# Attention products in four groups, softmax steps over two chunks at a time

### What is the reference?

```python
# A: sliding window of two chunks of 64, 8 query heads, 2 key heads, a sink per head
logits = einsum('bnqhgd,bnkhd->bnhgqk', qc, kc) * HEAD_DIM ** -0.5
logits = where(valid, logits, NEG_INF)
m = maximum(max(logits, -1, keepdims=True), sink)
p = exp(logits - m)
probs = p / (sum(p, -1, keepdims=True) + exp(sink - m))
out = einsum('bnhgqk,bnkhd->bnqhgd', probs, vc)
# B: u * (W_s layer_norm(v) + b) over blocks of 128 positions, (u, v) = split(gelu(z))
# C: 4 heads of cross-attention into 256 memory tokens
logits = einsum('bshd,bmhd->bhsm', q, k) * HEAD_DIM ** -0.5
out = einsum('bhsm,bmhd->bshd', softmax(logits, -1), v)
# merge
gates = sigmoid(h @ w_gate + b_gate).reshape(b, s, 3, D)
merged = gates[:, :, 0] * p_a + gates[:, :, 1] * p_b + gates[:, :, 2] * p_m
```

### What does the change do?

The products of attention are put together: all scores of branch A ahead of gate strip 5, all scores of branch C ahead of strip 12, all value products of branch A ahead of strip 13, those of branch C with the spatial gating's ahead of strip 20. Transposes stand ahead of strips 10, 11, 17 and 18, each over two chunks or one token tile, and are written over the scores that they come from. Row maximum, exponentials and normalisation of branch A are done for two chunks in one slot. There are now two scores areas (banks 2, 3 and 4, 5), two tiles for the transposed probabilities (the second is `z_raw`), two banks for the results, and columns of their own in `st` for each unit. The steps of the GELU, the memory's statistics and its evictions are moved to other slots, and the column offsets of the small constants shift by four.

```diff
+        turned_to = [probsT[:], z_raw[:]]
...
-        scores = PS[:, 1024:2048].rearrange("p (c k) -> p c k", k=256)
+        scores = [PS[:, 1024 * (1 + j):1024 * (2 + j)] for j in range(2)]
...
-            def swa_scores(n):
-                if n == 0:
-                    pe.wait_ge(sig["k_ready"], 1)
-                    pe.wait_ge(sig["q_ready"], 1)
-                for c in (0, 2, 1, 3):
-                    kv, pair = c // 2, c % 2
-                    rows = slice(CH * kv, CH * kv + CH)
-                    q = q_rope[rows, n, pair * P:(pair + 1) * P]
-                    last = pe.matmul(scores[:, c, 0:P], q, k_rot[rows, n * CH:n * CH + P], start=True, stop=True)
-                last.then_inc(sig["scored"], 1)
-            def swa_turn(n):
-                pe.wait_ge(sig["p_ready"], (n + 1))
-                for c in range(4):
-                    last = turn(bank(4)[:, c * P:(c + 1) * P], probs[n % 2][:, c * P:(c + 1) * P])
+            def swa_scores():
+                pe.wait_ge(sig["k_ready"], 1)
+                pe.wait_ge(sig["q_ready"], 1)
+                pe.wait_ge(sig["mem_evicted"], 2)
+                for two in range(2):
+                    for n in (2 * two, 2 * two + 1):
+                        for pair in range(2):
+                            for kv in range(2):
+                                rows = slice(CH * kv, CH * kv + CH)
+                                q = q_rope[rows, n, pair * P:(pair + 1) * P]
+                                o = 512 * kv + 256 * (n % 2) + P * pair
+                                last = pe.matmul(scores[two][:, o:o + P], q, k_rot[rows, n * CH:n * CH + P], start=True, stop=True)
+                    last.then_inc(sig["scored"], 1)
+            def swa_turn(two):
+                pe.wait_ge(sig["exp_done"], 18)
+                pe.wait_ge(sig["p_ready"], two + 1)
+                for n in range(2):
+                    for kv in range(2):
+                        for pair in range(2):
+                            o = 512 * kv + 256 * n + P * pair
+                            last = turn(scores[two][:, 512 * n + 256 * kv + P * pair:512 * n + 256 * kv + P * pair + P],
+                                        probs[two][:, o:o + P])
                 last.then_inc(sig["turned"], 1)
+            def swa_pv():
+                pe.wait_ge(sig["probsT_copied"], 2)
+                pe.wait_ge(sig["v_copied"], 1)
+                pe.wait_ge(sig["mem_rstd_ready"], 1)
+                pe.wait_ge(sig["mem_evicted"], 4)
+                for n in range(NCH):
+                    for kv in range(2):
+                        o = 512 * (n % 2) + 256 * kv
+                        last = pe.matmul(bank(6 + n // 2)[CH * kv:CH * kv + CH, 256 * (n % 2):256 * (n % 2) + 256],
+                                         v_tok[:, n * P + CH * kv:n * P + CH * kv + CH],
+                                         turned_to[n // 2][:, o:o + 256], start=True, stop=True)
+                    if n % 2:
+                        last.then_inc(sig["pv_done"], 1)
             def sgu():
                 pe.wait_ge(sig["ln_ready"], NT)
                 pe.wait_ge(sig["setup"], 2)
-                pe.wait_ge(sig["v_copied"], 1)
+                pe.wait_ge(sig["o_ready"], 1)
...
+            def mem_scores():
+                pe.wait_ge(sig["act_evicted"], 7)
+                pe.wait_ge(sig["probsT_copied"], 2)
+                pe.wait_ge(sig["mem_evicted"], 4)
+                for t in range(NT):
+                    for h in range(4):
+                        rows, o = slice(CH * (h % 2), CH * (h % 2) + CH), place(h) * MEM
+                        last = pe.matmul(scores[t][:, o:o + MEM], qm[rows, (h // 2) * T + t * P:(h // 2) * T + (t + 1) * P],
+                                         KM[rows, (h // 2) * MEM:(h // 2 + 1) * MEM], start=True, stop=True)
+                    last.then_inc(sig["scored"], 1)
             def mem_turn(t):
+                pe.wait_ge(sig["p_ready"], 2 + t + 1)
                 for j in range(4 * MT):
+                    last = turn(scores[t][:, j * P:(j + 1) * P], probs[t][:, j * P:(j + 1) * P])
                 last.then_inc(sig["turned"], 1)
+            def mem_pv():
+                pe.wait_ge(sig["probsT_copied"], 4)
+                pe.wait_ge(sig["o_ready"], 2)
+                for t in range(NT):
+                    for h in range(4):
+                        o0 = CH * (h % 2)
+                        for mt in range(MT):
+                            j = place(h) * MT + mt
+                            last = pe.matmul(bank(7)[o0:o0 + CH, 256 * t + (h // 2) * P:256 * t + (h // 2 + 1) * P],
+                                             VM[:, mt * 256 + h * CH:mt * 256 + (h + 1) * CH],
+                                             turned_to[t][:, j * P:(j + 1) * P], start=(mt == 0), stop=(mt == MT - 1))
                 last.then_inc(sig["pv_done"], 1)
...
             for g in range(GATES):
-                for n in range(NCH):
-                    if g == 3 * n + 3 + ATTEND:
-                        swa_turn(n)
-                    if g == 3 * n + 5 + ATTEND:
-                        swa_pv(n)
-                for n in range(NCH):
-                    if g == 3 * n + ATTEND:
-                        swa_scores(n)
-                if g == 4:
+                if g == 3:
                     pe.wait_ge(sig["mem_sum"], 3)
                     token_stat(mem_sq, bank(7), (0, P), sig["mem_stat"])
-                if g == 6:
+                if g == 5:
                     pe.wait_ge(sig["mem_rows_ready"], 1)
                     pe.wait_ge(sig["mem_ms"], 1)
                     spread(mem_rows, bank(7), (0, P), sig["mem_spread"])
-                if g == 14 + ATTEND:
+                    swa_scores()
+                for two in range(2):
+                    if g == 10 + two:
+                        swa_turn(two)
+                if g == 12:
+                    mem_scores()
+                if g == 13:
+                    swa_pv()
+                for t in range(NT):
+                    if g == 17 + t:
+                        mem_turn(t)
+                if g == 20:
                     sgu()
-                for t in range(NT):
-                    if g == 12 + ATTEND + 4 * t:
-                        mem_scores(t)
-                    if g == 15 + ATTEND + 4 * t:
-                        mem_turn(t)
-                    if g == 17 + ATTEND + 4 * t:
-                        mem_pv(t)
+                    mem_pv()
                 s = GATE0 + g
                 bank_free(s)
                 strip(s, bank(s % 2, T), H_both, TH, HALO, T)
...
+            def swa_exps(two):
+                act.wait_ge(sig["neg_max"], two + 1)
+                for c in range(8):
+                    i = 8 * two + c
+                    act.activation(probs[two][:, c * P:(c + 1) * P], scores[two][:, c * P:(c + 1) * P], ACT.Exp, scale=SCALE,
+                                   bias=st[:, ST_NEGM + i:ST_NEGM + i + 1],
+                                   accum_out=st[:, ST_SUM + i:ST_SUM + i + 1]).then_inc(sig["exp_done"], 1)
+                act.wait_ge(sig["shifted"], two + 1)
...
+            def turned_copy(i):
                 act.wait_ge(sig["turned"], i + 1)
-                act.activation(probsT[:, 0:width], PS[:, 2048:2048 + width], ACT.Copy).then_inc(sig["probsT_copied"], 1)
+                if i == 1:
+                    act.wait_ge(sig["z_ready"], 1)
+                if i >= 2:
+                    act.wait_ge(sig["pv_done"], 2)
+                act.activation(turned_to[i % 2], scores[i % 2], ACT.Copy).then_inc(sig["probsT_copied"], 1)
...
+            def swa_o(two):
+                act.wait_ge(sig["pv_done"], two + 1)
+                for n in range(2):
+                    act.activation(head_major(O_hi, 0, 4, (2 * two + n) * CH, CH),
+                                   bank(6 + two, 256, 256 * n).rearrange("p (s c) -> p s c", c=CH), ACT.Copy).then_inc(sig["o_hi"], 1)
...
                 if g == 5:
                     act.wait_ge(sig["mem_spread"], 1)
                     act.activation(mem_rstd_bc[:], bank(7, MEM), ACT.Copy).then_inc(sig["mem_rstd_ready"], 1)
+                gate_slot(g)
+                if g == 2:
+                    act.wait_ge(sig["mem_stat"], 1)
+                    mean_square(bank(7, MT), ST_MEM_MS, MT, sig["mem_ms"])
+                if g == 4:
                     gelu_tanh()
+                for two in range(2):
+                    if g == 5 + two:
+                        swa_exps(two)
+                    if g == 9 + two:
+                        turned_copy(two)
+                    if g == 13 + two:
+                        swa_o(two)
+                for t in range(NT):
+                    if g == 12 + t:
+                        mem_exps(t)
+                    if g == 17 + t:
+                        turned_copy(2 + t)
+                if g == 20:
                     sgu_o()
+                    mem_o()
...
```

(212 more changed lines are left out.)

60 lines of the change are left out of this document (5 added, 55 removed).

### What does the profiler show before the change?

One profiled execution on the slowest core, in us unless ns is written; L12 is line 12 of the kernel. 1 busy time (PEld: TensorE's weight loads), 2 busy tenths in 40 slices (PEclk: granted clock), 3 DMA queues, 4 the chain that ended last, 5 costly groups with the idle time before them and its releaser, 6 DMA issues.

```text
span 376.4 us, 6068 instructions; the slowest of 8 cores (374.1 to 376.4 us)
## 1 busy us (share of the span) xinstructions
PE 366.3 (97%) x2369; PEld 328.5 (87%) x2369; DVE 269.8 (72%) x407; ACT 211.6 (56%) x366; POOL 25.4 (7%) x37
## 2 busy tenths in 40 slices
PE   7999999999999999999999999999999999999992
PEld 5999999999999999998888888888888888888881
DVE  2985689988897756999978864578436774388652
ACT  4872796577656653525665944466345653465431
POOL 0050000100200002560000000000000000000000
PEclk9999999999999999999999999999999999999998
DMA  7989666565434464455686666456664557555502
GB/s 194 323 247 270 216 202 199 194 204 155 140 106 163 131 205 137 144 165 167 185 263 178 195 233 200 151 167 192 248 189 149 172 178 270 167 166 171 167 2 111
DMA packets 19500, 68.85 MB, mean 183 GB/s; under 512 B 2256, under 2 KB 2384, under 8 KB 19472
## 3 DMA queue, kind: packets, MB, share of 16 engines
q1 hardware_dynamic: 19008, 67.51, 56.6%
q0 software_dynamic: 320, 0.69, 0.7%
q10 hardware_dynamic: 144, 0.26, 0.2%
HBM read 66.72 MB, written 1.05 MB: 180 GB/s over the span
## 4 chain that ended last, share of the span: by engine, by line
PE 80%; DMA 7%; DVE 4%; issue 3%; POOL 2%; ACT 1%; SPq 1%; POOLq 0%; DVEq 0%; ACTq 0%
PE PS L464 20%; PE PS L465 10%; PE PS L234 8%; PE PS L537 7%; PE PS L536 7%; PE PS L538 7%; PE PS L235 7%; PE PS L236 7%; DMA RAW<-weights 7%; DVE W_lo L809 2%; PE PS L277 1%; SPq L204 1%; POOL z_raw L1276 1%; DVE z_raw L1135 1%; POOL z_raw L1274 1%
## 5 line engine op out<-in xcount | busy, mean ns | idle before, releaser
L809 DVE TENSOR_TENSOR W_lo<-RAW,W_hi 128x1024 fp32r<-128x1024 f32 x116 | 144.7, 1248 | 39.6 <-ACT W_hi L564 39.2
L564 ACT ACTIVATE W_hi<-RAW 128x1024 fp32r<-128x1024 f32 x116 | 122.1, 1055 | 79.7 <-PE PS L538 41.1
L464 PE MATMUL PS<-H,W_hi 128*128 128x512 f32 x256 | 90.7, 399 | 0.0
L465 PE MATMUL PS<-H,W_lo 128*128 128x256 f32 x256 | 71.9, 281 | 0.0
L234 PE MATMUL PS<-H,W_hi 128*128 128x256 f32 (+1 forms) x240 | 69.9, 291 | 0.1
L235 PE MATMUL PS<-H,W_hi 128*128 128x256 f32 (+1 forms) x240 | 68.1, 284 | 0.0
L236 PE MATMUL PS<-H,W_lo 128*128 128x256 f32 (+1 forms) x240 | 68.1, 284 | 0.0
L464 PEld LDWEIGHTS PS<-H,W_hi 128*128 128x128 f32 x256 | 48.1, 188 | 11.9
L234 PEld LDWEIGHTS PS<-H,W_hi 128*128 128x128 f32 x240 | 45.9, 191 | 3.1 <-issue 2.3
L465 PEld LDWEIGHTS PS<-H,W_lo 128*128 128x128 f32 x256 | 48.4, 189 | 0.1
L235 PEld LDWEIGHTS PS<-H,W_hi 128*128 128x128 f32 x240 | 45.9, 191 | 0.0
(11 more groups left out here) (188 smaller groups left out, 608.4 us busy)
## 6 DMA issues: line engine op xcount, KB each, us to landing
RAW<-weights SPq DMA_DIRECT2D x116, 512.0 KB, 3.7
XW<-xw SPq DMA_DIRECT2D x7, 416.0 KB, 9.1
mem_x<-memT SPq DMA_DIRECT2D x2, 512.0 KB, 11.4
yT<-G SPq DMA_DIRECT2D x3, 256.0 KB, 2.4
C<-small SPq DMA_DIRECT2D x1, 640.0 KB, 5.2
XW<-XW POOLq DMA_DIRECT2D x4, 128.0 KB, 9.9
mem_x<-gfin SPq DMA_DIRECT2D x1, 512.0 KB, 6.5
XW<-xw SPq DMA_DIRECT2D x1, 448.0 KB, 4.0
```

The costliest lines, as they stand in the source:

```text
L464: pe.matmul(out, wh, src[:, k, :, :].rearrange("p v t -> p (v t)"), start=start, stop=False)
L465: return pe.matmul(out[:, 0:T], wl, src[:, k, 0, :], start=False, stop=stop)
L564: act.activation(W_hi[s % W_SLOTS][:], RAW[s % RAW_SLOTS][:], ACT.Copy).then_inc(sig["w_hi"], 1)
L809: dve.tensor_tensor(lo[:], raw, f32(hi[:]), ALU.subtract).then_inc(sig["w_lo"], 1)
```

### How fast was the old version?

| what | value |
|---|---|
| time, median of 3 runs | 378.45 us (377.63 to 379.17) |
| profiled execution: span of the slowest core | 376.4 us (cores: 374.1 to 376.4) |
| granted TensorE clock, both dies | 0.996 and 0.997 |
| PE busy | 366.3 us, 97% |
| DVE busy | 269.8 us, 72% |
| ACT busy | 211.6 us, 56% |
| chain that ended last | PE 80%, DMA 7%, DVE 4%, issue 3%, POOL 2%, ACT 1% |
| W_hi strip, ACT L564 | 116 times, 1055 ns |
| W_lo strip, DVE L809 | 116 times, 1248 ns |
| idle of PE on a semaphore between 60 and 215 us | 0.4 us, once, in the output strips |

### What was expected?

TensorE was taken to bound the stage of the 24 gate strips. Fewer groups -2.4, wait at group 17 +3.2, at group 10 +0.5 make +1.3 us, taken as +0.8 for absorption: 379.2 us, range 376.7 to 381.5.

### Faster or slower?

The kernel now needs 0.88% more time.

| | before | after |
|---|---|---|
| time, first comparison, three executions each | 377.63 to 379.17 us | 381.39 to 381.75 us |
| ratio after to before, 95% interval | | 1.0088 (1.0073 to 1.0103) |
| ratio, second comparison | | 1.0116 (1.0091 to 1.014) |
| profiled execution, span of the slowest core | 376.4 us | 379.9 us |
| granted TensorE clock, both dies | 0.996, 0.997 | 0.991, 0.991 |

The kernel became 0.9% slower. Some executions, of every kernel, ran a few per cent longer with one die at a lower clock; they are left out of all numbers here.

The account below looks back on a forecast made before the run.

Parts of the forecast that it names:

- Fewer groups save 2.4 us: Gate-strip stage: twelve groups of small products become four, so eight times 0.3 us leave TensorE's chain, 2.4 us.
- the start of a group: Small products between gate strips: each group pays 0.1 us at its start, beside 0.12 us a product.
- eight score products: Attention scores in one group before the change: 1.06 us, taken as 0.12 us a piece plus 0.1 at the start.
- Ahead of strip 17 TensorE waits 3.2 us: Group 17: probabilities need 12.5 us from strip 13's end, TensorE wants them after 8.6; less 0.7 overlap, it waits 3.2.
- the path that was summed: ScalarE and VectorE hand-overs from strip 13's end to normalised probabilities: 12.5 us, less 0.7 for overlapping ends.
- Ahead of strip 10 it waits 0.5 us: Group 10: VectorE is late by some 0.5 us after two wide maxima, the keys' eviction and the GELU product.
- The waits may be partly absorbed: Gate-strip stage: three strips of weights ready ahead may partly absorb the waits, so +0.8 us instead of +1.3.
- The rival named in the prediction: Late ScalarE delays weight splits behind group 14; strips 17 to 19 wait 1.5 us more, 381.3 us; slower by over 0.5%: 0.26.

### Why was the prediction wrong?

The forecast was 379.2 us, no change within 0.5%: a gain from fewer groups, about cancelled by new waits. Measured was a slowdown of 0.9% (381.4 to 381.8 us).

The main cause of the slowdown is a new wait of TensorE, 3.2 us long, ahead of gate strip 17, together with the clock that falls because of it. The kernel after with two slots reordered on ScalarE and VectorE, and nothing else changed, has neither the wait nor the low clock and takes 376.0 to 377.4 us, 0.9957 of the kernel before (0.9939 to 0.9975). With the wait, the kernel after took 1.0088 and 1.0116 of the kernel before in two comparisons.

The step that failed is the price of this wait. The prediction had its length right, took 0.5 us off as absorbed, and put down nothing for the clock. The runs showed that nothing was absorbed and that the low clock cost 1.5 us more on a middle core, 1.2 to 2.7 us by core.

Step by step ("the stage" is the time from the statistics' product ahead of strip 3 to the first merged term of the branch stage):

- *Fewer groups save 2.4 us (eight times 0.3).* Right in kind, too small: the chains give 16.1 us for all of attention's products before and 13.0 after, 3.1 us saved. The term that was undersized is the start of a group, put at 0.1 us. Eight score records took 1.06 us in a group of the kernel before and sixteen take 1.93 us in the kernel after: 0.11 us each, where 0.12 had been taken, and 0.19 us for the start; with the 0.2 us of the slow product behind, a group costs 0.4 us. (What the prediction called eight score products are eight records of four products; the price of a group does not hang on it.) Eight single products of 64 rows, added amid full ones, cost 3.2 us more than the same eight with 128 rows, again 0.4 us each. The Trainium skill, TensorEngine Tiling (Array Packing), section Tiling Modes, says that changing the tiling mode drains TensorE; the 0.42 us against 0.22 for one product of 64 and of 128 rows, and the 0.32 against 0.12 for the product behind, agree with that.
- *Ahead of strip 17 TensorE waits 3.2 us for the first token tile's probabilities.* Measured 3.2 us, by the path that was summed: copies and low parts of branch A's results stand in both programs between steps that do not need them. That it fits to the tenth is in part luck: the path took 12.1 us where 11.8 had been summed, and TensorE's strips up to the wait took 8.8 us where 8.6 had been.
- *Not in the sum:* strip 16 began 0.3 us late. 12.0 us passed from the value products at 104.8 us to the wait at 116.8, where four strips take 11.5 and the first product 0.2; strip 16 stood until VectorE, late by the same hand-over, had evicted the bank of gate 14.
- *Ahead of strip 10 it waits 0.5 us.* Measured 0.5. Behind each of the two waits the transposes took 1.06 and 1.09 us at full clock in place of 0.92, another 0.3 us together.
- *The waits may be partly absorbed by weights ready ahead, so +0.8 in place of the +1.3 us of the sum.* This step was wrong. Nothing was absorbed: the wait was for probabilities, the transposes that need them stand ahead of strip 17 in TensorE's program, and no product of that strip ran before them, ready weights or not.
- *Put at nothing:* the clock. After 3.2 us without work the granted clock was 0.50 for up to 6 us; products of strips took 0.21 us in place of 0.12, eight transposes 1.97 in place of the 1.09 at full clock. With the idle time filled by 24 products whose results are unused, the clock stayed at 1.00 and the stage took 81.6 us on each core; without them it took 82.8 to 84.3 in the first execution profiled, median 83.1. So the fall costs 1.2 to 2.7 us, other on each core, and the metric takes the slowest core. In the second profile of the kernel after, two of eight cores kept the clock through the same wait and needed 81.5 and 81.6 us. The Trainium skill, TensorE: Matmul & The Clock Gate, section What's actually happening, has the two levels 2.4 and 1.2 GHz and says that an idle TensorE is put to the lower one; the traces agree on 14 of 16 core profiles, with 1.00 and 0.50 of full clock.
- *Also not in the sum:* the memory's sums stand one slot earlier on VectorE, and the statistics' product that needs them ahead of strip 3 in place of strip 4. VectorE is late for it by up to 0.9 us, on some cores not at all.

The sum as measured, for a middle core: -3.1 for the groups, +3.2 for the wait ahead of strip 17, +0.3 at strip 16, +0.5 for the wait ahead of strip 10, +0.3 for the transposes behind the two waits, +1.5 for the clock, +0.3 at strip 3 (between 0 and 0.9) make +3.0 us. The mean over cores of the span went from 375.4 to 378.6 us, +3.2.

The rival named in the prediction was that late weight splits hold up strips 17 to 19. It came near the time (381.3 us), but not by its cause: in the kernel after no wait of TensorE on a weight strip shows in the gate stage, and of a late bank only the 0.3 us at strip 16.

What stays open: how much of the whole time the clock alone takes. In the stage it is 1.5 us at the median. Between the whole times, the kernel with the filled wait (middle 380.7 us) was 0.9 us faster than the kernel after in its first comparison, with intervals that overlap, and 2.0 us faster than in its second, on another chip. Open is also why two of sixteen cores kept their clock.

### What carries over to other kernels?

When steps of two units of work are merged, write down for each engine what stands between a result and its next use in program order; an output copy placed ahead of a score's maximum or a normalisation delays the whole chain, and here moving such copies behind them turned +0.9% into -0.4%. A wait of some 3 us of a saturated TensorE must be priced with the clock it may cost afterwards, and since that differs by core, with the worst core. Read the number of products per window and the granted clock beside the busy share, which shows neither.

### What did the runs show of the hardware?

- A single product of 64 rows amid products of 128 rows costs 0.4 us beside its own time: 0.42 against 0.22 us for itself and 0.32 against 0.12 us for the next. In a group the price is paid once: 0.19 us at the start and 0.2 us behind.
- An fp32 product of 128 rows and 128 columns among fp32r ones takes 0.22 us, with no slow product behind.
- An idle time of 3.2 us brought the granted clock to 0.50 on 14 of 16 core profiles of the kernel after, and left it at 1.00 on two of them, in the same execution as six that fell. It did not always fall before work began again: on core 5 of the second profile TensorE was back at work from about 121.2 us, the clock was 1.00 up to 122 us and 0.50 in the two us behind. With 0.35 us idle in the same place it stayed at 1.00 on all eight cores.
